# Key/value projection and compressed-page products in rounded parts, pages in units of 11

## The chip, the core and the metric

The kernel runs on one core of one Trainium2 chip. A core has TensorE (PE, matrix products; its clock is granted at one of two levels, 1.2 or 2.4 GHz), VectorE (DVE), ScalarE (ACT), GpSimd (POOL) and SyncE (SP), which here only issues the transfers. The metric is the device time of one execution in microseconds (us). The kernel before takes 2647.62 us, the median of three runs (2642.25 to 2648.58).

## What is computed

One step of a two-layer decoder for 512 prompt tokens and 8 sequences with 8 new tokens each (576 tokens). The change lies between the layers, in the key/value side that layer 1 shares, and in the blocks that it makes of the cached pages:

```python
def key_side(h):
    kv = (rms_norm(h, kv_norm) @ w_kv).reshape(B, T, 3, 2, N_KV, HEAD_DIM)   # 1024 -> 1536
    return kv[:, :, 0], kv[:, :, 1], kv[:, :, 2]       # compressed, selected, window

past_c = cache_cmp_kv[page_table].reshape(B, PAST_LEN // 16, 16, 2, N_KV, HEAD_DIM)   # 32 pages each
first = einsum('bsjcgd,cjde->bscge', seg, cmp_w[:, :16])
second = einsum('bsjcgd,cjde->bscge', seg, cmp_w[:, 16:])
blk = first[:, :nc] + second[:, 1:nc + 1] + cbias       # nc = 255 for a sequence
kc, vc = rms_norm(blk[:, :, 0], k_norm[0]), blk[:, :, 1]
```

`cmp_w` holds one 64 by 64 matrix for each of 32 positions of a key and of a value. Outputs are the new rows of the three branches, and `s_win`, a copy of the 512-row window cache of each sequence, moved by 8 rows, with the 8 new rows at its end.

## The kernel before

The program is a list of blocks that run one after the other: the RWKV layer (`rw_front`, `rw_scan`, `rw_output`), its MLP, `attention_inputs` (the block of this change), `query`, the two attentions, the second MLP. Inside a block each engine has its own written list of instructions, and goes through it strictly in order; semaphores that count finished steps (`V`, `A`, `T`, `G` for DVE, ACT, PE and POOL) hold an instruction back until its inputs are there. No scheduler reorders anything.

`attention_inputs` has two parts. First the projection: DVE and ACT form the normalised tokens (L1859 to L1877), then PE computes five token tiles by three branches, each as 8 products of 128 rows and 512 columns in plain f32 (L1819); DVE and ACT take turns at copying results out of PSUM, norm the keys of two branches, and PE turns them around. SP loads the weights, copies the window cache (L1767) and stores rows. Second the compressed pages: `NU` = 16 units of 16 pages in three buffers `raw`. For each unit PE runs 16 products of 512 columns in f32 (`products`, L1660) straight from the loaded pages, DVE and ACT (`parts`) copy the two halves of the result to `f1` and `f2`, and after every second unit, which completes a sequence, come the sums, a norm and a transposition (`blocks_vector`, `blocks_tensor`, `norms_vector`). Two PSUM tiles alternate, so that the copies of one unit run under the products of the next. POOL has nothing to do in this block.

The MLPs already compute differently, and the change uses the same helpers: `rounded` (L281) has ACT write a copy rounded to the short format fp32r, `rest` (L288) subtracts it from the whole and writes the remainder, also rounded, and PE adds three products of the parts (high by high, high by low, low by high), each as one pass in fp32r (L319). A product in plain f32 appears in the trace as two MATMUL records.

Of the kernel before, what the change touches and what calls it, by code (L numbers as in the profile page):

```python
# [154 lines left out]
SBUF_WORDS = 52600  # L155
# [51 lines left out]
class Core:  # L207


    def __init__(self, nc, ctx, plan, dram):  # L210
        self.nc, self.ctx, self.d = nc, ctx, dram
        self.sb = ctx.enter_context(nc.sbuf_tensor("kept", [P, STAGE], F32))
# [532 lines left out]
def rw_scan(c):  # L745
# [332 lines left out]
    with nc.Block() as block:  # L1078
        @block.sync
        def _(sp):  # L1080
            sp.dma_start(tri.rearrange("p k n -> p (k n)"), d["tri"]).then_inc(*loaded.more())
            for s in range(LANES):
# [155 lines left out]
def project(c, seg, src, dst, at, block0):  # L1238
# [5 lines left out]
    x = [c.r(seg, at["x"], FT, NT), c.r(seg, at["x_low"], FT, NT)]  # L1244
    w = [[c.r(seg, at[f"{n}{k}"], FT, P) for n in ("high", "low")] for k in range(2)]
# [362 lines left out]
KVM = Map(ATT_END).put("w", FT * 1536).put("kv", 5 * 1536).put("kn", 5 * 512).put("sq", 5 * 512).put("ss", 40)  # L1608


CMP = Map(ATT_END)
for _n, _k in [("xp", 2 * SEQ * 2), ("raw0", SEG * 512), ("raw1", SEG * 512), ("raw2", SEG * 512)]:
    CMP.put(_n, _k)
CMP.of.update(f1=(CMP["xp"], 4 * NSEG), root=(CMP["xp"] + 4 * NSEG, 2 * NCS))
assert CMP.at <= SBUF_WORDS and CMP["raw1"] <= KVM["kv"]
CMPX = Map(MEM["x"])
for _n, _k in [("w", 2 * 8 * P), ("pe", 32), ("f2", 4 * NSEG), ("bk", 2 * NCS), ("bv", 2 * NCS),
               ("cb", 2), ("cb2", 2)]:
    CMPX.put(_n, _k)
assert CMPX.at <= MEM["x"] + FT * NT  # L1620
NKC = NCQ + NB * NCS
HALF = NPG // 2
NU = 2 * NB


def attention_inputs(c):

    nc, V, A, T, S, d = c.nc, c.V, c.A, c.T, c.S, c.d  # L1630
    raw = [c.v(CMP[f"raw{k}"], HALF, 2, NKV, 8, 8) for k in range(3)]
    xp = c.v(CMP["xp"], 2, NKV, 8, SEQ // SEG)
    w, pe_ = c.v(CMPX["w"], 2, 8, P), c.v(CMPX["pe"], 2, SEG)
    f1, f2 = c.v(CMP["f1"], 4, NSEG), c.v(CMPX["f2"], 4, NSEG)
    bk, bv, rr = c.v(CMPX["bk"], 2 * NCS), c.v(CMPX["bv"], 2 * NCS), c.v(CMP["root"], 2 * NCS)
    cb, cb2 = c.v(CMPX["cb"], 2), c.v(CMPX["cb2"], 2)
    kct, vc = c.v(ATT["kct"], 2, NKC), c.v(ATT["vc"], 1 + 2 * NB, 256)
    got = c.load("cmp_weights_loaded")
    landed = [c.load(f"raw{k}_loaded") for k in range(3)]
    rows = [slice(0, HD), slice(HD, P)]  # L1640
    n0 = SEQ // SEG

    def columns(u):

        return (0, n0) if u < 0 else (u % 2 * P, P)

    def products(pe, u):

        src = xp if u < 0 else raw[u % 3]
        o = c.ps[2 + u % 2]  # L1650
        n = columns(u)[1]
        if u >= 0:
            pe.wait_ge(*landed[u % 3].all())
        if u >= 1:
            pe.wait_ge(*V.at("cmp", f"part{u - 2}"))
            pe.wait_ge(*A.at("cmp", f"part{u - 2}"))
        for k in range(2):
            for j in range(8):
                x = src[:, k, :, j] if u < 0 else src[:, :, k, :, j].rearrange("p n g s -> p g n s")
                mm = pe.matmul(o[:, 512 * k:512 * k + 4 * n], w[:, k, j], x, start=j == 0, stop=j == 7)  # L1660
        mm.then_inc(*T.step(f"mm{u}"))

    def parts(e, steps, copy, u, second):

        lo, n = columns(u)
        e.wait_ge(*T.at("cmp", f"mm{u}"))
        dst = f2 if second else f1
        for par in range(2):
            for k in range(2):
                src = c.ps[2 + u % 2][rows[second], 512 * k:512 * k + 4 * n].rearrange(  # L1670
                    "p (a o n) -> p a o n", o=2, n=n)[:, :, par]
                copy(dst[rows[par], 2 * k:2 * k + 2, lo:lo + n], src).then_inc(*steps.step(f"part{u}"))  # L1672

    def blocks_vector(v, b, nb, kdst, vdst):

        u = 2 * b + 1
        v.wait_ge(*V.own())
        v.wait_ge(*A.at("cmp", f"part{u}"))
        v3 = lambda t: t[:, 0:2 * nb].rearrange("p (a n) -> p a n", a=2)
        if b >= 0:  # L1680
            v.wait_ge(*T.at("cmp", f"values{b - 1}"))
# [7 lines left out]
    def norms_vector(v, b, nb, kdst, vdst):  # L1689
        v3 = lambda t: t[:, 0:2 * nb].rearrange("p (a n) -> p a n", a=2)  # L1690
        v.wait_ge(*T.at("cmp", f"norm{b}"))
        v.tensor_scalar(rr[:, 0:2 * nb], c.ps[0][:, 0:2 * nb], 1.0 / HD, EPS, ALU.mult, ALU.add).then_inc(
            *V.step(f"mean{b}"))
        v.wait_ge(*T.at("cmp", f"values{b}"))
# [4 lines left out]
        v.wait_ge(*A.at("cmp", f"root{b}"))  # L1699
# [1297 lines left out]
```

## Time and profile before

| | |
|---|---|
| median of three runs | 2647.62 us |
| the profiled execution | 2653.37 us, its span 2651.6 us |
| mean granted clock | 0.948 of full speed |
| PE busy | 2437.2 us (92%) |
| DVE / ACT / POOL busy | 1385.0 / 904.4 / 774.1 us |
| PE products of the projection (L1819) | 105.6 us busy |
| PE products of the pages (L1660) | 228.4 us busy |
| POOL between 1150 and 1520 us | nothing |

Times in the rows are from the start of the span. A busy time in a row of a group is the time in which at least one of its instructions ran, a mean is of single instructions, which overlap on PE. The first number behind a bar is the idle time of the engine just before instructions of the group.

### The profile page before, as it was taken

To read this page: it belongs to the slowest core of one execution; us is meant where nothing else is said; L and a number is where in the kernel's file an instruction comes from. 1 tells how busy PE (TensorE), PEld (TensorE's weight loads), DVE (VectorE), ACT (ScalarE), POOL (GpSimd) and SP (SyncE) were. 2 spreads that over 40 slices of the span, in tenths; PEclk is the share of its full clock that TensorE was granted. 3 is DMA by queue.
4 is the path that set the end of the run, shared out by engine and by line. 5 is a ranking of instruction groups with operands and counts; after the bars stand their busy time and mean duration, and the time that the engine had idled before them with its cause. 6 is when DMAs were issued, how large, how long until landed. Compare 5 with 4: busy or idle time off the path is not lost. (4 is left out here: it accounts for less than half of the span.)

```text
span 2651.6 us, 62243 instructions
## 1 busy us (share of the span) xinstructions
PE 2437.2 (92%) x25616; PEld 1985.1 (75%) x25616; DVE 1385.0 (52%) x2833; ACT 904.4 (34%) x2023; POOL 774.1 (29%) x460
## 2 busy tenths in 40 slices
PE   5999799986899999989999898997999978999998
PEld 3777699965799999944544385565766677999998
DVE  7216665536577773022233435774777746777600
ACT  2205344315222121110101145765888822222210
POOL 0001000110267665200000023772222204677641
PEclk8999899967899999999999987997999988999999
DMA  2121000012122223151898310005777612222231
GB/s 106 55 64 57 8 4 12 28 39 90 59 72 79 87 74 119 49 221 47 323 326 280 118 58 1 2 1 185 253 251 251 224 64 67 79 87 79 94 99 61
DMA packets 109448, 276.58 MB, mean 104 GB/s; under 512 B 13657, under 2 KB 14554, under 8 KB 107290
## 3 DMA queue, kind: packets, MB, share of 16 engines
q1 hardware_dynamic: 109210, 273.19, 30.5%
q8 instruction: 176, 2.88, 0.4%
q14 instruction: 62, 0.51, 0.1%
HBM read 264.42 MB, written 16.97 MB: 106 GB/s over the span
## 5 line engine op out<-in xcount | busy, mean ns | idle before, releaser
L319 PE MATMUL ps<-parts 128*128 128x288 f32 x6144 | 815.1, 295 | 7.4 <-POOL parts L288 7.4
L319 PEld LDWEIGHTS ps<-parts 128*128 128x128 f32 x6144 | 814.2, 188 | 8.1 <-POOL parts L288 8.1
L288 POOL TENSOR_TENSOR parts<-kept,parts 128x1024 fp32r<-128x1024 f32 (+1 forms) x120 | 320.7, 2673 | 119.5 <-ACT parts L283 112.3
L293 POOL TENSOR_TENSOR parts<-kept 128x1024 fp32r<-128x1024 f32 (+1 forms) x92 | 191.5, 2081 | 378.2 <-DMA kept<-in_wall 188.6
L1660 PE MATMUL ps<-mix,kept 128*128 128x512 f32 (+1 forms) x544 | 228.4, 579 | 0.3 <-DMA mix<-in_cmp_pool 0.3
L1660 PEld LDWEIGHTS ps<-mix,kept 128*128 128x128 f32 x544 | 101.4, 194 | 120.8 <-issue 119.7
L2292 POOL TENSOR_SCALAR mix<-mix 128x128 f32<-128x128 f32 (+3 forms) x128 | 136.7, 1087 | 71.9 <-DVE mix L2266 71.8
L288 POOL TENSOR_TENSOR query_rounded<-mix,query_rounded 128x1024 fp32r<-128x1024 f32 x8 | 16.0, 2000 | 466.8 <-ACT query_rounded L283 466.8
L2769 POOL TENSOR_TENSOR mix<-mix 128x512 f32<-128x512 f32 x64 | 67.0, 1047 | 252.7 <-ACT mix L2793 197.9
L1599 DVE TENSOR_TENSOR kept<-kept,ps 128x576 f32<-128x576 f32 x16 | 12.1, 756 | 245.9 <-PE ps L319 245.9
L702 PE MATMUL ps<-mix 128*128 128x288 f32 x512 | 126.4, 410 | 2.7 <-DVE mix L507 2.4
L1512 ACT ACTIVATE kept<-kept 128x576 f32<-128x576 f32 x44 | 30.2, 687 | 281.0 <-DVE kept L1585 281.0
L702 PEld LDWEIGHTS ps<-mix 128*128 128x128 f32 x512 | 98.1, 192 | 31.0 <-DVE mix L507 2.8
L1573 DVE TENSOR_SCALAR kept<-kept 128x512 f32<-128x512 f32 x44 | 69.1, 1570 | 84.7 <-ACT kept L1509 84.3
L283 ACT ACTIVATE parts<-kept 128x1408 fp32r<-128x1408 f32 (+1 forms) x44 | 49.6, 1127 | 186.5 <-PE ps L319 135.9
L1819 PE MATMUL ps<-mix,kept 128*128 128x512 f32 (+1 forms) x240 | 105.6, 600 | 5.3 <-DVE kept L1877 5.3
L1672 DVE COPY mix<-ps 64x256 f32<-64x256 f32 (+1 forms) x68 | 24.6, 401 | 156.4 <-PE ps L1660 155.9
L1024 ACT ACTIVATE mix<-ps 64x128 f32<-64x128 f32 (+4 forms) x180 | 58.6, 351 | 136.9 <-DVE mix L990 37.0
L1929 ACT ACTIVATE kept<-ps 64x256 f32<-64x256 f32 (+1 forms) x68 | 21.6, 367 | 208.7 <-PE ps L1660 208.3
L1819 PEld LDWEIGHTS ps<-mix,kept 128*128 128x128 f32 (+1 forms) x240 | 43.1, 181 | 64.9 <-issue 59.0
L1585 DVE SCALAR_TENSOR_TENSOR kept<-kept 128x64 f32<-128x64 f32 x88 | 89.7, 1020 | 0.0
L2518 PE MATMUL ps<-mix 128*128 128x128 f32 x576 | 84.9, 290 | 1.2 <-issue 1.2
(470 smaller groups left out, 4870.0 us busy)
## 6 DMA issues: line engine op xcount, KB each, us to landing
mix<-in_cmp_pool SPq DMA_DIRECT2D x256, 256.0 KB, 4.9
mix<-in_slc_pool SPq DMA_DIRECT2D x192, 256.0 KB, 3.7
kept<-in_wall SPq DMA_DIRECT2D x88, 512.0 KB, 3.5
mix<-in_wall SPq DMA_DIRECT2D x48, 512.0 KB, 3.5
kept<-in_wdown SPq DMA_DIRECT2D x32, 704.0 KB, 4.1
kept<-in_slc_pool SPq DMA_DIRECT2D x64, 256.0 KB, 3.8
out_s_win<-in_state_win SPq DMA_DIRECT2D x1, 8064.0 KB
mix<-in_wkv SPq DMA_DIRECT2D x8, 768.0 KB, 10.3
```

What stands on the lines that cost most here:

```text
L288: return e.tensor_tensor(low.bitcast(F32R), whole, high, ALU.subtract)
L293: e.tensor_tensor(high.bitcast(F32R), whole, c.c("one").to_broadcast([P, whole.shape[1]]), ALU.mult).then_inc(*steps.step())
L319: mm = pe.matmul(out, l[:, f, :].bitcast(F32R), m[:, first + f, a:b].bitcast(F32R), start=first + f == 0 and k == 0, stop=last and f == n ...
L702: mm = pe.matmul(c.ps[z % 2][:, o:o + b - a], ring[z % 2][:, k], xis[n][:, k, a:b], start=k == 0, stop=k == FT - 1)
L1024: copy = lambda o, x: act.activation(o, x, ACT.Copy).then_inc(*A.step(name))
L1573: v.tensor_scalar(out, gp[k][:, 0:SEQ], convw(0, m), convb(m), ALU.mult, ALU.add).then_inc(*V.step())
L1585: v.scalar_tensor_tensor(out=gs, in0=sam(gp[k], tap, TS), scalar=convw(tap, m), in1=gs, op0=ALU.mult, op1=ALU.add).then_inc(*V.step(f"conv ...
L1660: mm = pe.matmul(o[:, 512 * k:512 * k + 4 * n], w[:, k, j], x, start=j == 0, stop=j == 7)
L1819: mm = pe.matmul(bank[n % 7][0:m, :], x[:, f, t * P:t * P + m], wkv[:, f, br, :], start=f == 0, stop=f == FT - 1)
L2292: g.tensor_scalar(x, x, fac[n % 2][:, par, 0:1], None, ALU.mult).then_inc(*G.step(f"scaled{n}"))
L2518: mm = pe.matmul(spread[:, P * a:P * (a + 1)], sel[:, a], inv[n % 2], start=True, stop=True)
L2769: g.tensor_tensor(masks[n % 2].rearrange("p (a n) -> p a n", n=64), rel.unsqueeze(1).to_broadcast([P, 8, 64]), blocks[i % 2][:, 8 * ch:8 * ...
```

## The change

The projection becomes three passes, one for each branch (selected, window, compressed). A pass has 8 pieces, one for each 128 rows of the weights; a piece is loaded (256 KB, ring of four), rounded by ACT, its remainder taken by POOL, and PE then runs 5 tiles by 3 products of 512 columns in fp32r. Three pieces' parts fit at a time. The tokens are rounded by ACT, with the remainder on DVE.

The pages come in 24 units (11, 11 and 10 pages of a sequence) over four slots. A unit is split into four quarters by its contraction rows. For each quarter ACT writes the high part to one of four buffers (one for each quarter, shared by all units), then DVE (quarters 0 and 2) or POOL (quarters 1 and 3) replaces the loaded values by the remainder, in place, and PE runs 12 products of 352 (or 320) columns. The high part of a quarter can be written once PE has done with the same quarter of the unit before. The prompt's own blocks and the bias stay in f32.

The copy of the window cache is issued in `rw_scan` instead. The scratch for descriptors shrinks to 1024, which makes the room for the buffers; the other edits name memory regions anew.

```diff
-HALF = NPG // 2
-NU = 2 * NB
+UNIT_PAGES = (11, 11, 10)
+FIRST_PAGE = (0, 11, 22)
+NU = 3 * NB
...
+    def round_piece(act, z):
+        act.wait_ge(piece_got[z % 4].sem, 16 * (z // 4 + 1))
+        if z >= 3:
+            act.wait_ge(*T.at(seg, f"piece{z - 3}"))
+        rounded(act, wraw[z % 4], wpart[z % 3][0]).then_inc(*A.step(f"piece{z}"))
+    def round_quarter(act, u, q):
+        n = count(u)
+        if q == 0:
+            act.wait_ge(*filled(u))
+        if u >= 1:
+            act.wait_ge(*T.at(seg, f"quarter{u - 1}_{q}"))
+        rounded(act, raw[slot(u)][:, 0:n, q], quarter[q][:, 0:n]).then_inc(*A.step(f"high{u}_{q}"))
+    def rest_quarter(e, steps, u, q):
+        n = count(u)
+        e.wait_ge(*A.at(seg, f"high{u}_{q}"))
+        rest(e, raw[slot(u)][:, 0:n, q], quarter[q][:, 0:n], rest_of[slot(u)][:, 0:n, q]).then_inc(
+            *steps.step(f"low{u}_{q}"))
     def products(pe, u):
...
+        for q in range(4):
+            k, steps = q // 2, (V, G)[q % 2]
+            pe.wait_ge(*steps.at(seg, f"low{u}_{q}"))
+            for j in range(4):
...
+                for i, (l, r) in enumerate(((0, 0), (0, 1), (1, 0))):
+                    mm = pe.matmul(o[:, 512 * k:512 * k + 32 * n].rearrange("p (n x) -> p n x", x=32),
+                                   wj[l].bitcast(F32R), xj[r].bitcast(F32R),
...
+            mm.then_inc(*T.step(f"quarter{u}_{q}"))
+            if q == 3:
+                T.labels[f"mm{u}"] = T.n
...
     def parts(e, steps, copy, u, second):
...
+        e.wait_ge(*T.at(seg, f"mm{u}"))
...
         @block.sync
-            sp.dma_start(d["s_win"][:, 0:WIN - TS, :], d["state_win"][:, TS:, :]).then_inc(*moved.more())
...
+            sp.wait_ge(*T.at(seg, "piece23"))
+            load_unit(sp, 1)
+            store_pass(sp, 2)
...
+            for u in range(3, NU):
+                load_unit(sp, u)
+        @block.gpsimd
+            for z in range(len(pieces)):
+                g.wait_ge(*A.at(seg, f"piece{z}"))
+                rest(g, wraw[z % 4], *wpart[z % 3]).then_inc(*G.step(f"piece{z}"))
...
             for u in range(NU):
+                for q in (1, 3):
+                    rest_quarter(g, G, u, q)
         @block.tensor
+            for z, (p, f) in enumerate(pieces):
+                pe.wait_ge(*G.at(seg, f"piece{z}"))
...
+            products(pe, 0)
...
+            products(pe, 1)
+            prompt_products(pe)
...
+            for u in range(2, NU):
                 products(pe, u)
...
         @block.vector
+            for u in range(2, NU):
+                if u + 1 < NU:
+                    rest_quarter(v, V, u + 1, 0)
+                if u % 3 == 0:
+                    blocks_vector(v, u // 3 - 1)
+                parts(v, V, v.tensor_copy, u, 0)
+                if u + 1 < NU:
+                    rest_quarter(v, V, u + 1, 2)
...
+                if u % 3 == 0:
+                    norms_vector(v, u // 3 - 1)
         @block.scalar
+            for f in range(FT):
+                act.wait_ge(*V.at(seg, f"unit{f}"))
+                rounded(act, unit[f % 3], high[:, f]).then_inc(*A.step(f"high{f}"))
+            for z in range(3, 10):
+                round_piece(act, z)
...
+            for u in range(2, NU):
+                if u + 1 < NU:
+                    round_quarter(act, u + 1, 0)
+                if u % 3 == 0:
+                    act.wait_ge(*V.at(seg, f"blocks{u // 3 - 1}"))
                 parts(act, A, copy, u, 1)
-                if u % 2 == 0:
-                    root(act, u // 2 - 1, NCS if u else NCQ)
+                for q in range(1, 4):
+                    if u + 1 < NU:
+                        round_quarter(act, u + 1, q)
...
+                if u % 3 == 0:
+                    root(act, u // 3 - 1)
```

The rows of the next three fences are instructions in the order of one engine's list, with what they wait for. ACT before, two units of one sequence: the copies of a unit's second half (L1929) and the root of the norm (L1720).

```order
L1929 ACTIVATE kept<-ps 64x2x128 [waits tensor_steps,vector_steps]
L1929 ACTIVATE kept<-ps 64x2x128 x3
L1720 ACTIVATE mix<-mix 128x510 [waits vector_steps]
L1929 ACTIVATE kept<-ps 64x2x128 [waits tensor_steps]
L1929 ACTIVATE kept<-ps 64x2x128 x3
```

ACT now, two units in the middle of a sequence: `high_rounded` are the four buffers of high parts (L288 is `rounded`), `mix<-ps` the copies of the unit whose products have ended (L2116).

```order
L288 ACTIVATE high_rounded<-mix 128x1280 [waits tensor_steps,cmp_slot0_loaded]
L2116 ACTIVATE mix<-ps 64x2x88 [waits tensor_steps]
L2116 ACTIVATE mix<-ps 64x2x88 x3
L288 ACTIVATE high_rounded<-mix 128x1280 [waits tensor_steps] x3
L288 ACTIVATE high_rounded<-mix 128x1408 [waits tensor_steps,cmp_slot1_loaded]
L2116 ACTIVATE mix<-ps 64x2x80 [waits tensor_steps]
L2116 ACTIVATE mix<-ps 64x2x80 x3
L288 ACTIVATE high_rounded<-mix 128x1408 [waits tensor_steps] x3
```

One of the four roundings of the next unit stands ahead of the copies, three stand behind them. DVE now, from the end of a sequence on: `slot_rounded` is a loaded unit with its remainder (L293 is `rest`), L1810 and L1814 are the sums of a sequence, L1795 the copies of a unit's first half, L1826 to L1836 the norm.

```order
L293 TENSOR_TENSOR slot_rounded<-mix,high_rounded 128x11x128 [waits scalar_steps]
L1810 SCALAR_TENSOR_TENSOR kept<-mix 128x510 [waits scalar_steps,tensor_steps,vector_steps]
L1810 SCALAR_TENSOR_TENSOR mix<-mix 128x510
L1814 TENSOR_TENSOR mix<-kept 128x510 [waits vector_steps]
L1795 COPY mix<-ps 64x2x88 [waits tensor_steps]
L1795 COPY mix<-ps 64x2x88 x3
L293 TENSOR_TENSOR slot_rounded<-mix,high_rounded 128x11x128 [waits scalar_steps]
L1826 TENSOR_SCALAR mix<-ps 128x510 [waits tensor_steps]
L1831 COPY mix<-ps 128x256 [waits tensor_steps]
L1831 COPY mix<-ps 127x256
L1834 RECIPROCAL mix<-mix 128x510 [waits scalar_steps]
L1836 SCALAR_TENSOR_TENSOR mix<-kept,mix 128x2x255 [waits vector_steps]
```

Before, DVE's list held the same sums, copies and norm without the two remainders; POOL's list, empty in this block before, holds two remainders for each unit.

## Rows read from the trace of the kernel before

**Rows 1.** The page's busy times: us, share of the span, instructions.

```profile
PE 2437.2 (92%) x25616; PEld 1985.1 (75%) x25616; DVE 1385.0 (52%) x2833; ACT 904.4 (34%) x2023; POOL 774.1 (29%) x460
```

**Rows 2.** Stretches: length, engines' busy time (instructions), granted clock, DMA share, GB/s.

```profile
1150.00:1160.00 10.00, 5.13 (x8) 2.30 (x9) 8.66 (x12) 1.05 (x2) 0.00 (x0) 0.66 0.92 382
...
1300.00:1350.00 50.00, 49.74 (x120) 21.63 (x119) 14.14 (x23) 4.55 (x13) 0.00 (x0) 1.00 1.04 381
...
1510.00:1520.00 10.00, 2.92 (x6) 1.49 (x6) 7.58 (x11) 1.76 (x5) 0.00 (x0) 0.67 0.00 0
```

**Rows 3.** Groups by shape, 1135 to 1520 us: busy us, mean ns, idle before.

```profile
L1660 PE MATMUL ps<-mix,kept 128*128 128x512 f32 x512 | 222.1, 591 | 0.3 <-DMA mix<-in_cmp_pool 0.3
...
L1700 DVE RECIPROCAL mix<-mix 128x510 f32<-128x510 f32 x8 | 26.7, 3339 | 0.2
L1672 DVE COPY mix<-ps 64x256 f32<-64x256 f32 x64 | 23.9, 413 | 151.0 <-PE ps L1660 150.5
L1929 ACT ACTIVATE kept<-ps 64x256 f32<-64x256 f32 x64 | 20.9, 376 | 198.8 <-PE ps L1660 198.4
...
L1683 DVE SCALAR_TENSOR_TENSOR kept<-mix,kept 128x510 f32<-128x510 f32 x16 | 11.3, 748 | 0.3
...
L1949 ACT ACTIVATE mix<-ps 64x512 f32<-64x512 f32 x8 | 4.7, 593 | 0.4 <-PE ps L1828 0.2
```

**Rows 4.** In order of time, the start of the projection.

```profile
1141.02 4.13 SPq L1765 DMA_DIRECT2D mix<-in_wkv  x8
...
1153.99 5.92 DVE L1877 SCALAR_TENSOR_TENSOR kept<-kept 128x576 f32<-128x576 f32 x8
...
1154.87 20.50 PE L1819 MATMUL ps<-mix,kept 128*128 128x512 f32 x43 [5.29 <-DVE kept L1877]
```

**Rows 5.** In order of time, from the projection to the first pages.

```profile
1260.79 0.59 PE L1819 MATMUL ps<-mix,kept 128*64 128x512 f32 x1
...
1262.15 1.94 PE L1828 MATMUL ps<-kept,mix 128*128 128x128 f32 x16 [0.19 <-ACT mix L1942]
...
1266.59 5.94 PE L1837 MATMUL ps<-kept 128*128 128x2 f32 x32 [2.50 <-DVE mix L1758]
...
1278.90 0.69 ACT L1929 ACTIVATE kept<-ps 64x64 f32<-64x64 f32 x4 [9.86 <-PE ps L1660]
```

**Rows 6.** In order of time, the end of the block and the next one's first transfer.

```profile
1509.82 1.33 ACT L1929 ACTIVATE kept<-ps 64x256 f32<-64x256 f32 x4 [12.15 <-PE ps L1660]
...
1513.58 2.07 PE L1709 MATMUL ps<-mix,kept 128*128 128x510 f32 x2 [3.79 <-DVE mix L1687]
...
1521.61 0.34 SPq L2001 DMA_DIRECT2D mix<-in_wall  x1
```

**Rows 7.** In order of time, first MLP's last stage: start, length, engine, instruction, idle before.

```profile
1061.40 1.38 ACT L283 ACTIVATE parts<-kept 128x1408 fp32r<-128x1408 f32 x1 [7.36 <-PE ps L319]
1062.86 3.24 POOL L288 TENSOR_TENSOR parts<-kept,parts 128x1408 fp32r<-128x1408 f32 x1 [5.50 <-ACT parts L283]
...
1070.14 1.38 ACT L283 ACTIVATE parts<-kept 128x1408 fp32r<-128x1408 f32 x1 [7.36 <-PE ps L319]
```

**Rows 8.** In order of time, DVE and POOL at the start of the query block.

```profile
1526.18 2.00 POOL L288 TENSOR_TENSOR query_rounded<-mix,query_rounded 128x1024 fp32r<-128x1024 f32 x1 [416.38 <-ACT query_rounded L283]
1526.71 2.08 DVE L288 TENSOR_TENSOR query_rounded<-kept,query_rounded 128x576 fp32r<-128x576 f32 x1 [3.51 <-ACT query_rounded L283]
...
1529.44 0.74 DVE L288 TENSOR_TENSOR query_rounded<-kept,query_rounded 128x576 fp32r<-128x576 f32 x1
```

**Rows 9.** Remainders by L288: shortest, median, longest in ns, first and last start.

```profile
L288 DVE TENSOR_TENSOR rw_out_rounded<-mix,rw_out_rounded x8: 1218/1226/1226, 641.0 to 683.8; 128x1024 fp32r<-128x1024 f32 x8
...
L288 POOL TENSOR_TENSOR query_rounded<-mix,query_rounded x8: 1996/2002/2002, 1526.2 to 1590.6; 128x1024 fp32r<-128x1024 f32 x8
```

**Rows 10.** In order of time, DVE and POOL in the first MLP.

```profile
1010.23 7.22 POOL L288 TENSOR_TENSOR parts<-kept,parts 128x1408 fp32r<-128x1408 f32 x2 [3.25 <-ACT parts L283]
1010.80 3.56 DVE L288 TENSOR_TENSOR parts<-kept,parts 128x576 f32 x1
```

More of the change, by code:

```diff
@@ L255, in r @@
             n *= k
-        lo, t = self.parts[stage]
+        lo, t = self.parts[stage] if stage else self.kept_parts
         assert at >= lo
@@ L1607 @@
 ATT_END = ATT.at
[L1608 to L1615, printed above, removed]
+FREE_AT = ATT["gate"]
+PAGES = 11
+QUARTER = PAGES * 128
+CMP = Map(FREE_AT).put("f1", 4 * NSEG).put("f2", 4 * NSEG).put("root", 2 * NCS).put("bv", 2 * NCS)
@@ L1620 @@
 assert CMPX.at <= MEM["x"] + FT * NT
+KVX = Map(ATT["kct"]).put("high", FT * NT).put("low", (FT - 1) * NT)
+KVM = Map(KVX.at).put("low7", NT)
+for _k in range(3):
+    KVM.put(f"w_high{_k}", 512).put(f"w_low{_k}", 512)
+for _k in range(3):
+    KVM.put(f"unit{_k}", NT)
+for _k in range(4):
+    KVM.put(f"ring{_k}", 512)
+assert KVM.at <= CMP["slot1"]
+KVM.at = CMP["slot1"]
+KVM.put("kv0", 5 * 512).put("kv1", 5 * 512).put("kn0", 5 * 256).put("kn1", 5 * 256).put("sq", 5 * 256)
+KVM.put("ss0", 20).put("ss1", 20).put("w", 2 * 8 * P).put("pe", 32)
@@ L1626, in attention_inputs @@
 def attention_inputs(c):
[L1630 to L1636, printed above, removed]
+    nc, V, A, T, S, G, d = c.nc, c.V, c.A, c.T, c.S, c.G, c.d
@@ new lines, in turn_keys, with evict @@
+    def turn_keys(pe, p):
+        for k in range(2):
+            pe.wait_ge(*V.at(seg, f"normed{p}_{k}"))
+            for t, m in tiles[4 * k:4 * k + 4]:
+                for pair in range(2):
+                    mm = pe.transpose(turned_at(p, t)[:, pair, 0:m],
+                                      kn[p][0:m, t, 2 * pair:2 * pair + 2].rearrange("p g n -> p (g n)"),
+                                      c.c("ident")[0:m, 0:m])
+        mm.then_inc(*T.step(f"turned{p}"))
+    def evict(e, steps, copy, p, which):
+        for t, m in tiles:
+            if t % 2 == which:
+                if t < 2:
+                    e.wait_ge(*T.at(seg, f"piece{8 * p + 7}"))
+                    if p == 2:
+                        e.wait_ge(*stored[0].all())
+                        e.wait_ge(*G.at(seg, "values0"))
+                        e.wait_ge(*V.at(seg, "normed0_1"))
+                copy(kv[p % 2][0:m, t], own(p, t)[0:m, :]).then_inc(*steps.step(f"copied{p}"))
@@ L1904, in _ @@
[L1904 to L1906 removed]
+                if f:
+                    low(f - 1)
+            low(FT - 1)
+            for p in range(2):
+                evict(v, V, v.tensor_copy, p, 1)
+                v.wait_ge(*A.at(seg, f"copied{p}"))
+                v.wait_ge(*V.own())
+                key_squares(v, p, 0)
+                key_squares(v, p, 1)
+                key_norms(v, p, 0)
+                key_norms(v, p, 1)
+                keep_keys(v, p)
```

509 lines of the change are left out of this document (300 added, 209 removed).

## The prediction

> **What bounds the kernel now.** I read the page's busy times first, then the table of stretches around the block that changes, then its groups by shape, and last the order of time at its edges and in the MLP that already works in rounded parts. The reader is to see in the first that PE has 92% of the span [rows 1], so that what counts is when PE is fed; in the second, that PE is busy without a gap through the pages at the full clock, with transfers at up to 381 GB/s beside it [rows 2]; in the third, that the page products waited 0.3 us for data in all, while ACT idled 198.4 us and DVE 150.5 us for PE [rows 3]. So the block is bound by PE's own work, and POOL is free.
>
> The marks that the sum uses: the first projection product starts at 1154.87, 0.88 us after DVE's first scaled tokens [rows 4]; the last ends at 1261.4 (1260.79 and 0.59) [rows 5]; the last page product ends at 1509.8, and the next block issues its first transfer at 1521.6, a tail of 11.8 us [rows 6].
>
> **The change part by part.**
>
> *Price of a product.* In f32 a product of 512 columns costs 222.1 / 256 = 0.868 us (512 records, two each) [rows 3]. In rounded parts the last stage of the MLP goes from one unit to the next in 1070.14 - 1061.40 = 8.74 us [rows 7]; that unit is 11 row blocks x 3 products x 2 halves = 66 products of 288 columns, so 0.132 us each. Widths of 512 and 352 aren't in the trace. By columns they cost 0.235 and 0.162 us; if a pass costs a quarter of f32, 0.217 and 0.149. I take the middle, 0.225 and 0.155.
>
> *Projection.* 120 products in f32 go, 24 pieces x 15 x 0.225 = 81.0 us come. The first product now also waits for a rounding (0.67) and a remainder (0.74 [rows 8], the 576-column form), and starts at 1156.4. ACT rounds all eight token blocks before weight piece 3, and DVE makes one of those in 0.74 + 0.74 (5.92 / 8 [rows 4], and the remainder): eight end near 1166, piece 3 is then rounded (0.6) and its remainder taken (512 of 1408 columns of 3.24 us, 1.2), ready at 1168.9; PE has done three pieces at 1166.5 and waits 2.4. At later pieces ACT and POOL need 1.8 us against 3.4 on PE, so they stay ahead; I put 4 us for the two pass boundaries and the key turns. End: 1156.4 + 81.0 + 2.4 + 4 = 1243.8, which is 17.6 us earlier than before.
>
> *First three units.* Unit 0 is loaded and split under the last pieces. Unit 1's load is issued only behind the last piece: 11 x 256 KB at 381 GB/s [rows 2] is 7.6 us, with 2 for issue and landing 9.8. ACT then rounds quarter 0 (1.4), makes the eight prompt copies of 4.9 us in all (8 x 0.59 [rows 3], overlapped), rounds quarter 1 at 17.3, and the chain below brings unit 1's end to 27.4. The prompt's products and the bias took from 1266.6 to the copy of their result at 1278.9 before, 12 us, behind an idle stretch of PE [rows 5]; here PE comes straight from products, and I put 9. Unit 2 then ends at 43, that is 1286.8.
>
> *A middle unit.* This is the step that decides. ACT's list has the copies of unit u ahead of the roundings of quarters 1 to 3 of unit u + 1, and the copies wait for all products of u. So from that end on: four copies (20.9 / 64 = 0.33 for 256 columns, 0.3 for 176) 1.2; rounding 1.38 [rows 7]; POOL's remainder of quarter 1, 3.24 [rows 7]; DVE's of quarter 2, 1.63 (1226 ns for 1024 [rows 9], by columns with the 744 of 576); POOL's of quarter 3, 3.24; PE's last quarter 12 x 0.155 = 1.86; five hand-overs of 0.08 (1061.40 + 1.38 to 1062.86 [rows 7]) 0.35. Sum 12.9 us, of which PE works 7.4. That the three remainders stand in a row is read from the trace: beside POOL's remainder DVE's of 576 columns takes 2.08 us, ending 0.6 us after POOL, and 0.74 alone [rows 8]; in the MLP 3.56 us beside POOL's, ending 0.5 us after the first of POOL's pair (3.61 each) [rows 10], so a waiting DVE gets its turn between two of POOL's. A unit of 10 pages costs 11.7. The first unit of a sequence adds 1.4: ACT's copies wait for the two sums (0.75 each [rows 3]) on DVE, which stand behind a remainder. Units 3 to 23: 14 x 12.9 + 7 x 11.7 + 7 x 1.4 = 272.3. The root, the reciprocal (3.34 [rows 3]) and the norm hide behind POOL's two remainders; uncovered they would cost up to 6 a sequence.
>
> The Trainium skill has the rule for this, on the page "SBUF — State Buffer", section "Who interferes with whom": a VectorE instruction with two inputs in SBUF contends with a GpSimd instruction that reads SBUF, and the later one is blocked for the whole of the other. The rows above agree (2.08 against 0.74). By that rule the time is the forecast, without it that of the second rival.
>
> *POOL's price.* Its 1024-column remainder takes 2.00 us in the query block [rows 9], which would make 2.75 of 1408; the same shape in the MLP takes 3.24. I take 3.24, the row with the very shape; the other is the first rival.
>
> *Clock.* Between quarters 0 and 1 PE now idles about 4.2 us in each unit. The trace shows the granted clock down after idle stretches of 5.29 us [rows 2, 4] and 3.79 us [rows 2, 6], to the lower level, 1.2 GHz, in part of the stretch. I take half the units with one quarter at half speed, net 0.6 us of 1.86 since quarter 3 is waited for anyway: 21 x 0.3 = 6.3.
>
> *At nothing.* The window copy moves under the scan, whose PE work needs no transfer; its 16.5 MB (8 x 504 x 512 words, read and written) lay beside the projection, which didn't wait for it (uncovered, 43 us at 381 GB/s). Loads need 7.6 us of each 12.9. The smaller scratch and the renamed regions issue nothing.
>
> *Sum.* 1286.8 + 272.3 + 6.3 + 11.8 = 1577.2 against 1521.6: 55.6 us later. The profiled execution took 2653.4, so 2709; the median lies 5.8 lower, and the forecast for it is **2703 us**. Its own range, from the two prices of a product (3.2 on the projection, 0.1 a unit) and from no to a full quarter lost to the clock, is 2688 to 2730.
>
> **The rivals.** *POOL is quicker* (2.75): 0.5 us less, twice in each of 24 units, 24 us: 2679. For it speaks the query's row, against it the very shape in the MLP.
>
> *The remainders run side by side*, the other side: if POOL's and DVE's don't exclude each other on the slots, the unit is 1.2 + 1.38 + 2 x 3.24 + 1.86 + 0.35 = 11.3 (10.4 with 10 pages), 231 us in all, and sums and the first units lose their waits: 1243 + 40 + 231 + 12 = 1526, with less idle time for the clock: 2652, not slower. It decides once the sum of what stands between two units' ends is under about 10.5 us. The rows on DVE beside POOL speak against it; for it, only that no instruction of this form (in place, in four strips) has run.
>
> *The clock stays low after each gap.* Quarters 1 and 2 at half speed end at 6.1 + 2 x 3.7 = 13.5, later than the remainder of quarter 3 (10.9): 15.4 a unit, 21 x 2.5 = 52 in place of 6.3: 2749. Rows 2 and 6 speak for it, the PE work on either side of the gap against it.
>
> *The change does what its columns say*: 120 x 0.868 - 81 and 256 x 0.868 - 1152 x 0.155, 67 us less, 2580. It needs the remainders ready before PE asks, which ACT's order excludes.
>
> **How the numbers follow.** Forecast 0.52, POOL quicker 0.18, low clock 0.16, side by side 0.09, the columns 0.02, else 0.03. The range 2660 to 2755 holds the first three and leaves out 0.15 or so. About 0.3% (8 us) is what can be told from no change here: side by side mostly falls within it, the columns and a rest of it below: faster 0.06, same 0.09, slower 0.85.
>
> **What would show it.** In the profile after: the last projection product near 1244; unit ends 12.9 us apart within a sequence, POOL's remainder near 3.2 us and back to back with DVE's; PE's idle time before the page products put down to POOL and DVE, some 5 us a unit; transfers far under 381 GB/s there. It is wrong if DVE's remainders of 1.6 us run inside POOL's, if PE is busy without gaps in the pages, or if the gaps are put down to transfers.

## The result and the profile after

| | before | after |
|---|---|---|
| median of the runs | 2647.15 us (2642.25 to 2648.58) | 2720.07 us (2715.99 to 2726.7) |
| ratio | | 1.0281, interval 1.0255 to 1.0307 |
| profiled execution, its span | 2653.37, 2651.6 us | 2726.7, 2724.9 us |
| first transfer of the block | 1141.0 | 1143.9 |
| last projection product ends | 1261.4 | 1246.9 |
| third unit's copies on ACT | | 1300.9 |
| last unit's copies on ACT | 1509.8 | 1583.8 |
| first transfer of the next block | 1521.6 | 1595.3 |

The change made the kernel 2.8% slower: 73 us by the medians, 73 by the profiles. The block gains 17.4 us in its projection and loses 88 behind it. The busy times of the page, as in [rows 1]:

```profile
PE 2437.7 (89%) x26376; PEld 2140.7 (79%) x26376; DVE 1540.3 (57%) x2905; ACT 1050.6 (39%) x2184; POOL 992.5 (36%) x535
```

PE is as busy as before, in a longer span. The groups by shape in the block (busy us, mean ns of one, idle before, and what ended it) are to be read against [rows 3]:

```profile
L1765 PE MATMUL ps<-high_rounded,kept_rounded 128*128 128x352 f32 x512 | 158.6, 386 | 51.1 <-POOL slot_rounded L293 39.1 <-DVE slot_rounded L293 12.0
L293 POOL TENSOR_TENSOR slot_rounded<-mix,high_rounded 128x1408 fp32r<-128x1408 f32 x32 | 124.6, 3916 | 113.9 <-ACT high_rounded L288 113.9
L293 DVE TENSOR_TENSOR slot_rounded<-mix,high_rounded 128x1408 fp32r<-128x1408 f32 x32 | 115.6, 3627 | 62.9 <-ACT high_rounded L288 62.9
L1765 PE MATMUL ps<-slot_rounded,kept_rounded 128*128 128x352 f32 x256 | 97.5, 381 | 0.0
...
L2116 ACT ACTIVATE mix<-ps 64x176 f32<-64x176 f32 x64 | 16.6, 308 | 82.7 <-DVE mix L1814 46.0 <-PE ps L1765 32.5 <-DVE mix L1810 3.9
```

Before, the page products waited 0.3 us in all; now those of 352 columns alone wait 51.1, for POOL and DVE. POOL waits 113.9 us for ACT, and ACT waits 82.7 us before the copies of a unit's result, for PE's products and DVE's sums: each waits for another in a ring. DVE's remainder has a mean of 3627 ns where 1.63 was forecast for it alone. The order of time through one unit in the middle, the second of its sequence (start, length, engine, instruction, idle before):

```profile
1392.91 0.69 DVE L1814 TENSOR_TENSOR mix<-kept 128x510 f32<-128x510 f32 x1
...
1393.20 0.34 PE L1765 MATMUL ps<-high_rounded,kept_rounded 128*128 128x352 f32 x1
...
1393.64 1.06 ACT L2116 ACTIVATE mix<-ps 64x176 f32<-64x176 f32 x4 [7.65 <-DVE mix L1814]
1394.73 3.95 ACT L288 ACTIVATE high_rounded<-mix 128x1408 fp32r<-128x1408 f32 x3
1396.19 7.75 POOL L293 TENSOR_TENSOR slot_rounded<-mix,high_rounded 128x1408 fp32r<-128x1408 f32 x2 [6.25 <-ACT high_rounded L288]
1397.43 3.43 DVE L293 TENSOR_TENSOR slot_rounded<-mix,high_rounded 128x1408 fp32r<-128x1408 f32 x1 [2.66 <-ACT high_rounded L288]
1399.44 0.58 PE L1765 MATMUL ps<-high_rounded,kept_rounded 128*128 128x352 f32 x1 [2.05 <-POOL slot_rounded L293]
...
1407.57 1.06 ACT L2116 ACTIVATE mix<-ps 64x176 f32<-64x176 f32 x4 [4.27 <-PE ps L1765]
```

From one start of the copies to the next it is 13.93 us: copies 1.06, rounding of quarter 1 and hand-over 1.49, POOL's remainder 3.25, and then from PE's start at 1399.44 to the copies at 1407.57, 8.1 us for three quarters whose 36 products cost 6.5 at full clock. The stretches of the same unit say why (length, busy us of PE, PEld, DVE, ACT, POOL, granted clock, transfer share, GB/s):

```profile
1394.98:1397.40 2.42, 2.41 (x15) 2.08 (x13) 0.00 (x0) 2.42 (x3) 1.21 (x1) 1.00 0.45 149
1397.40:1399.44 2.04, 0.00 (x1) 0.01 (x1) 2.00 (x1) 1.28 (x2) 2.04 (x2) 1.00 0.90 296
1399.44:1400.40 0.96, 0.96 (x3) 0.96 (x4) 0.96 (x1) 0.00 (x0) 0.96 (x1) 0.56 0.88 254
1400.40:1401.40 1.00, 1.00 (x5) 1.00 (x5) 1.00 (x3) 0.00 (x0) 1.00 (x1) 0.50 1.05 342
...
1403.40:1404.40 1.00, 1.00 (x7) 1.00 (x6) 1.00 (x1) 0.00 (x0) 0.54 (x1) 1.00 1.08 404
```

PE works a quarter at 1.00, idles 2.04 us, and restarts at a granted clock of 0.50, the lower level of 1.2 GHz, for more than 3 us before it is back at 1.00. The unit ends (starts of ACT's copies) are 13.3, 12.9 and 11.9 us apart in the first whole sequence, and then 13.9, 13.9 and 13.0 in every other. In those PE idles 3.60, 2.05 and 2.92 us between quarters 0 and 1. The first units:

```profile
1260.67 1.39 ACT L288 ACTIVATE high_rounded<-mix 128x1408 fp32r<-128x1408 f32 x1 [12.18 <-DMA mix<-in_cmp_pool]
...
1287.45 0.33 PEld L1765 LDWEIGHTS ps<-high_rounded,kept_rounded 128*128 128x128 f32 x1
...
1299.56 1.39 ACT L288 ACTIVATE high_rounded<-mix 128x1408 fp32r<-128x1408 f32 x1 [13.92 <-DMA mix<-in_cmp_pool]
1300.85 0.99 ACT L2116 ACTIVATE mix<-ps 64x160 f32<-64x160 f32 x4
```

ACT waits 12.2 us for unit 1, and 13.9 for unit 3, whose load SP issues only behind the bias; the bias ends where unit 2's weights begin to load (1287.45), and 12 us later unit 3 is there. The copies of unit 2 stand in ACT's list behind that rounding.

### The profile page after: what moved, and what is told of

It is laid out like the page before. It is cut to its first block and busy times, and to the rows that moved or that the text cites. A ratio compares the mean times of both kernels' runs of the same rounds, so it can differ in the third digit from the quotient of the medians.

```text
span 2724.9 us, 64171 instructions
## 1 busy us (share of the span) xinstructions
PE 2437.7 (89%) x26376; PEld 2140.7 (79%) x26376; DVE 1540.3 (57%) x2905; ACT 1050.6 (39%) x2184; POOL 992.5 (36%) x535
## 5 line engine op out<-in xcount | busy, mean ns | idle before, releaser
L293 POOL TENSOR_TENSOR parts<-kept,parts 128x1024 fp32r<-128x1024 f32 (+1 forms) x120 | 320.1, 2668 | 118.2 <-ACT parts L288 111.0
L1765 PE MATMUL ps<-high_rounded,kept_rounded 128*128 128x352 f32 (+1 forms) x768 | 231.9, 379 | 73.7 <-POOL slot_rounded L293 58.5
L293 POOL TENSOR_TENSOR slot_rounded<-mix,high_rounded 128x1408 fp32r<-128x1408 f32 (+1 forms) x48 | 180.9, 3790 | 162.1 <-ACT high_rounded L288 162.1
L1765 PEld LDWEIGHTS ps<-high_rounded,kept_rounded 128*128 128x128 f32 x768 | 164.3, 225 | 84.1 <-POOL slot_rounded L293 66.2
L293 DVE TENSOR_TENSOR slot_rounded<-mix,high_rounded 128x1408 fp32r<-128x1408 f32 (+1 forms) x48 | 152.1, 3188 | 84.4 <-ACT high_rounded L288 84.4
L1765 PE MATMUL ps<-slot_rounded,kept_rounded 128*128 128x352 f32 (+1 forms) x384 | 143.8, 375 | 0.0
L288 ACT ACTIVATE high_rounded<-mix 128x1408 fp32r<-128x1408 f32 (+1 forms) x96 | 123.1, 1342 | 30.7 <-DMA mix<-in_cmp_pool 30.2
L288 ACT ACTIVATE parts<-kept 128x1408 fp32r<-128x1408 f32 (+1 forms) x44 | 49.6, 1128 | 192.9 <-PE ps L324 139.6
L573 POOL TENSOR_TENSOR mix<-mix 128x576 f32<-128x576 f32 x6 | 9.9, 1642 | 244.5 <-ACT mix L596 244.5
L2001 PE MATMUL ps<-kv_w_rounded,kv_x_rounded 128*128 128x512 f32 (+1 forms) x345 | 84.4, 399 | 6.9 <-DVE kv_x_rounded L293 6.9
```

What stands on the lines that cost most here:

```text
L288: return act.activation(high.bitcast(F32R), whole, ACT.Copy)
L293: return e.tensor_tensor(low.bitcast(F32R), whole, high, ALU.subtract)
L1765: mm = pe.matmul(o[:, 512 * k:512 * k + 32 * n].rearrange("p (n x) -> p n x", x=32), wj[l].bitcast(F32R), xj[r].bitcast(F32R), start=q % 2 ...
L2001: mm = pe.matmul(own(p, t)[0:m, :], xs[l].bitcast(F32R), wpart[z % 3][r].bitcast(F32R), start=f == 0 and k == 0, stop=f == FT - 1 and k == 2)
```

## The experiments

All were run beside the kernel before, whose median was 2646 to 2648 us each time; ratios are to it. Differences are between medians.

**Order of ACT's list.**

```diff
-                parts(act, A, copy, u, 1)
                 for q in range(1, 4):
+                    if q == 3:
+                        parts(act, A, copy, u, 1)
                     if u + 1 < NU:
                         round_quarter(act, u + 1, q)
```

> ACT's list is changed alone: the roundings of quarters 1 and 2 of the next unit stand ahead of the copies of a unit, the rounding of quarter 3 behind them. Theory (the order of ACT's list makes the unit as long as a chain copies 1.06 + rounding 1.38 + POOL's remainder 3.24 + three quarters on PE): the rounding and the remainder of quarter 1 then run under PE's quarters 2 and 3, and a unit falls from 13.5 us to between PE's own 8.8 (48 products of 0.181) and the 9.7 that two remainders on POOL (3.24) and two on DVE (1.63) need one after the other, with sums some 10 us; 21 units of 3 to 3.5 us less are 63 to 75 us: 2645 to 2657 us. Rival (the remainders' mutual exclusion itself bounds the unit, in whatever order): about 12.9 us a unit, 2707 or more.

Measured: 2678.61 us, ratio 1.0127 (1.0109 to 1.0145), 41.5 below the changed kernel. The direction of the theory, not its size. ACT's copies no longer mark the ends of the products, since two roundings stand ahead of them (2.7 us after PE in the first row of copies below). PE's last products end 8.7, 11.9 and 13.6 us apart in the last four sequences, with 11.4 to 12.6 for the third unit in the ones before. In order of time, the first unit of a sequence and the two behind it:

```profile
1403.28 0.34 PE L1765 MATMUL ps<-slot_rounded,kept_rounded 128*128 128x352 f32 x1
...
1411.61 0.34 PE L1765 MATMUL ps<-high_rounded,kept_rounded 128*128 128x352 f32 x1
1412.84 1.12 PE L1849 MATMUL ps<-mix,kept 128*128 128x510 f32 x2 [0.89 <-DVE mix L1814]
...
1414.67 1.04 ACT L2116 ACTIVATE mix<-ps 64x176 f32<-64x176 f32 x4
...
1419.54 3.34 DVE L1834 RECIPROCAL mix<-mix 128x510 f32<-128x510 f32 x1
...
1422.92 2.47 DVE L1836 SCALAR_TENSOR_TENSOR mix<-kept,mix 128x510 f32<-128x510 f32 x1
1423.85 1.06 ACT L2116 ACTIVATE mix<-ps 64x176 f32<-64x176 f32 x4 [0.82 <-PE ps L1765]
...
1425.31 1.48 DVE L293 TENSOR_TENSOR slot_rounded<-mix,high_rounded 128x1280 fp32r<-128x1280 f32 x1
```

In the first unit 46 products follow each other in 8.33 us, 0.181 each, without a gap: there the order was the whole cause. The second waits for the sums (0.89) and for the products of the norm. And DVE's norm (3.34 and 2.47) now stands ahead of the first remainder of the third unit, which starts 1.5 us after PE has ended; PE idles 3.13 us, and the granted clock is 0.50 from 1427 to 1431. The third unit gives its gain back. The 2.47 is itself a price of POOL's remainder, which runs beside it from 1421.93 to 1424.84: in the changed kernel the same instruction takes 0.75.

**Products that fill the wait.**

```diff
+FILL = 12
...
             mm.then_inc(*T.step(f"quarter{u}_{q}"))
+            if q == 0 and u >= 3:
+                for j in range(FILL):
+                    pe.matmul(c.ps[0][:, 512:864], w_parts[0][:, j * P:(j + 1) * P].bitcast(F32R),
+                              w_parts[0][:, 0:352].bitcast(F32R), start=True, stop=True)
```

> From unit 3 on PE runs 12 more products of 352 columns, of constant parts into an unused half bank, between quarters 0 and 1, where it otherwise waits 2.05 us for POOL; their results are not used. Theory (the wait lets the granted clock fall to 0.50, and quarter 1 then takes 3.5 us in place of 2.2): the clock stays at 1.00, quarter 1 takes 2.2, a unit loses 1.0 to 1.3 us: 21 units give 21 to 27 us, 2693 to 2699 us. Rival (quarter 1 at half speed is hidden behind the remainder of quarter 3): the time stays at 2720, or rises by up to 5 us since the 12 products are 2.2 us long.

Measured: 2704.7 us, ratio 1.0217 (1.0196 to 1.0237), 15.4 below the changed kernel, where 21 to 27 were expected. Stretches across the end of the fill and quarter 1:

```profile
1419.80:1421.80 2.00, 2.00 (x13) 1.76 (x11) 0.26 (x1) 2.00 (x3) 1.50 (x1) 1.00 1.01 296
1421.80:1423.80 2.00, 0.29 (x2) 0.23 (x2) 2.00 (x1) 2.00 (x2) 2.00 (x2) 1.00 0.91 323
1423.80:1425.80 2.00, 2.00 (x12) 2.00 (x12) 2.00 (x2) 0.26 (x1) 2.00 (x1) 1.00 1.06 382
```

With more work on PE the kernel is faster: the clock stays at 1.00 behind the rest of the wait (1.71 us), and the unit ends are 13.2, 13.0 and 11.9 apart, 38.1 a sequence in place of 40.8. The clock's share is 0.9 us a unit, a little under the theory, and the first whole sequence had none of it to give back (38.0 in the changed kernel too); the rival is out. In one unit of the later sequences the clock still fell to 0.50, behind a wait of 1.71 us like the others, and the unit end came 14.0 after the one before.

**All remainders on DVE.**

```diff
-            k, steps = q // 2, (V, G)[q % 2]
+            k, steps = q // 2, V
...
-                if u + 1 < NU:
-                    rest_quarter(v, V, u + 1, 2)
+                for q in range(1, 4):
+                    if u + 1 < NU:
+                        rest_quarter(v, V, u + 1, q)
```

> All four remainders of a unit on DVE, none on POOL; the order of ACT's list as in the changed kernel. Theory (POOL's remainder of 3.24 us and its exclusion of DVE's stand in the chain): the chain becomes copies 1.06 + rounding 1.38 + DVE's remainder 1.63 + three quarters of 2.18 + hand-overs 0.3 = 10.9 us against 13.5, 21 x 2.6 = 55 us less, and some 5 us in the first units: 2660 us; no remainder of DVE is then longer than 1.65 us. Rival (two engines share the remainders, and DVE alone, with 6.5 us of remainders, 1.2 of copies and 8 us of sums and norm a sequence, is the bound): 13 us or more in the first unit of a sequence, 2700 us or more.

Measured: 2688.7 us, ratio 1.0168 (1.0145 to 1.0191), 31.4 below the changed kernel, about half of what the theory said. Shortest, median and longest ns of the remainders, first of the changed kernel, then of this one:

```profile
L293 DVE TENSOR_TENSOR slot_rounded<-mix,high_rounded x47: 1484/3429/4616, 1239.9 to 1574.4; 128x1408 fp32r<-128x1408 f32 x31, 128x1280 fp32r<-128x1280 f32 x16
```

```profile
L293 DVE TENSOR_TENSOR slot_rounded<-mix,high_rounded x95: 1484/1619/1627, 1239.3 to 1547.1; 128x1408 fp32r<-128x1408 f32 x63, 128x1280 fp32r<-128x1280 f32 x32
```

Without POOL's remainders none of DVE's is longer than 1627 ns; with them the median was 3429. One engine alone is quicker than the two. The second unit of a sequence takes 11.01 (10.9 expected); of the others all but two take 12.3 to 13.8. Before a third unit PE waits 3.2 us for DVE, as above with the norm ahead of the first remainder.

**The window copy back in the projection.**

```diff
-            sp.dma_start(d["s_win"][:, 0:WIN - TS, :], d["state_win"][:, TS:, :]).then_inc(*stored.more())
...
+                if z == 3:
+                    sp.dma_start(d["s_win"][:, 0:WIN - TS, :], d["state_win"][:, TS:, :]).then_inc(*moved.more())
                 if z == 7:
```

> The copy of the window cache is issued in the projection again, behind the fourth weight piece, and not in the scan; all else as changed. Theory (its transfers at the start of the scan are why the granted clock rose to 1.00 only at 310 us in place of 305, 2 to 3 us upstream of the block): the block starts 2 to 3 us earlier, and the weight pieces, 256 KB in 3.4 us, leave the queues room: 2717 us. Rival 1 (the rise of the clock varies by itself): 2720. Rival 2 (16.5 MB beside the pieces make ACT wait for them): up to 43 us more in the projection, 2760.

Measured: 2734.37 us, ratio 1.0328 (1.0308 to 1.0347), 14.3 above the changed kernel. The projection's products as a group, first of the changed kernel, then of this one:

```profile
L2001 PE MATMUL ps<-kv_w_rounded,kv_x_rounded 128*128 128x512 f32 (+1 forms) x345 | 84.4, 399 | 6.9 <-DVE kv_x_rounded L293 6.9
```

```profile
L2004 PE MATMUL ps<-kv_w_rounded,kv_x_rounded 128*128 128x512 f32 (+1 forms) x345 | 86.4, 406 | 22.4 <-POOL kv_w_rounded L293 15.5 <-DVE kv_x_rounded L293 6.9
```

The block starts at 1141.02 again, 2.9 us earlier than in the changed kernel's profile, with nothing else changed ahead of it: it is the copy that makes it start later. The theory's reason falls: the granted clock is 0.50 between 305 and 310 us without the copy too. In the projection the copy now holds up the small pieces, which PE waits 15.5 us for: the second rival, at a third of its bound. In the kernel before, the weights came in eight transfers ahead of the copy, and the products waited for no transfer.

**Plain pages.** The diff shows the products; roundings and remainders of the pages are gone, and the weights of the pages are loaded whole.

```diff
-                xj = [quarter[q][:, 0:n, cols], rest_of[slot(u)][:, 0:n, q, cols]]
-                for i, (l, r) in enumerate(((0, 0), (0, 1), (1, 0))):
...
+                mm = pe.matmul(o[:, 512 * k:512 * k + 32 * n].rearrange("p (n x) -> p n x", x=32),
+                               w[:, k, 4 * (q % 2) + j], raw[slot(u)][:, 0:n, q, 32 * j:32 * (j + 1)],
```

> The changed kernel with the page products in plain f32: no rounding and no remainder of a page unit, 16 products of 352 or 320 columns for a unit straight from the four slots; the projection in rounded parts, the window copy and all orders stay as changed. Theory (the projection gains its 17.4 us, all of the loss is the page units): the page products cost what they cost before (0.868 us for 512 columns, so 9.55 us a unit of 11, 222 us in all) without a gap, the window copy takes back 2.9: 2630 to 2636 us, faster than both kernels. Rival (units of 11 pages over four slots, with the load of the third unit issued late, are themselves slow): gaps put down to transfers at the units' starts, 2645 us or more.

Measured: 2636.82 us, ratio 0.996 (0.9944 to 0.9976), 83.3 below the changed kernel, and less than 1 us over the theory's range. The group of its products:

```profile
L1758 PE MATMUL ps<-mix,kept 128*128 128x352 f32 x512 | 158.1, 465 | 3.2 <-DMA mix<-in_cmp_pool 2.5 <-DVE mix L1788 0.6
```

They wait 3.2 us in all. The whole loss was in the page units, and there was little to win in them: from last product to last product a unit of 11 pages that nothing delays is 9.7 us here, and 8.7 at its best in rounded parts, in the run with ACT's order.

**The two remedies together**, with the copies of both halves on ACT:

```diff
-                parts(act, A, copy, u, 1)
                 for q in range(1, 4):
+                    if q == 3:
+                        parts(act, A, copy, u, 0)
+                        parts(act, A, copy, u, 1)
```

> All remainders of the pages on DVE, ACT's roundings of quarters 1 and 2 ahead of the copies, and from unit 2 on both halves' copies on ACT. Theory (what bounds a unit is then PE's own 8.7 us, with 1.7 a sequence for the norm's products, or DVE's four remainders of 1.63 and 8 us of sums and norm a sequence, 9.2): 9.3 us a unit in place of 13.5, 21 x 4.2 = 88 us less than the changed kernel, 2625 to 2640 us. Rival (waits between ACT and DVE in a row, and the clock that falls with them, stay): units of 11 us as with the remainders on DVE alone, 2660 us or more.

Measured: 2678.29 us, ratio 1.0125 (1.0107 to 1.0143): no better than the order alone. The theory fails.

```profile
1452.90 3.34 DVE L1833 RECIPROCAL mix<-mix 128x510 f32<-128x510 f32 x1
1456.28 0.75 DVE L1835 SCALAR_TENSOR_TENSOR mix<-kept,mix 128x510 f32<-128x510 f32 x1
...
1456.94 5.69 DVE L293 TENSOR_TENSOR slot_rounded<-mix,high_rounded 128x1280 fp32r<-128x1280 f32 x4
...
1458.58 0.61 PE L1764 MATMUL ps<-high_rounded,kept_rounded 128*128 128x320 f32 x1 [3.87 <-ACT mix L2114]
```

It took DVE's load as a sum (9.2 us a unit), but the norm falls in one piece ahead of the next unit's first remainder; PE waits 3.87 us and restarts at 0.50. The row names ACT, whose copies end about when the first remainder does (1456.40 + 2.14 against 1456.94 and some 1.5); by the kernel PE waits there for the remainder and for copies two units back. PE's last products end 8.7, 10.5 and 13.3 to 14.4 us apart, much as with the order alone.

**The prompt ahead of unit 1.**

The lists of ACT and DVE are put in the same order; the diff shows PE's:

```diff
-            products(pe, 1)
             pe.wait_ge(*got.all())
             pe.wait_ge(*A.at(seg, "segments"))
             prompt_products(pe)
...
             mm.then_inc(*T.step("bias"))
+            products(pe, 1)
```

> Order of the first units alone: the prompt's copies on ACT, its products and the bias on PE stand ahead of unit 1 in place of behind it. Theory (of the 11 us by which the first three units came later than forecast, most is that the load of unit 3 waits for the bias, which stands behind unit 1, whose own load lands late): the bias ends some 15 us earlier, the load of unit 3 is issued then, unit 2's copies no longer wait behind the rounding of unit 3, and the block ends 8 to 12 us earlier: 2708 to 2712 us. Rival (the first units are bound by the remainders, not by loads): within 3 us of 2720.

Measured: 2713.99 us, ratio 1.0259 (1.0238 to 1.0281), 6.1 below the changed kernel. The rounding of unit 3:

```profile
1287.89 1.40 ACT L288 ACTIVATE high_rounded<-mix 128x1408 fp32r<-128x1408 f32 x1
```

It waits for nothing now (13.92 in the changed kernel), and unit 3 ends 8.0 us earlier in the block; 6.9 are left at the block's end. The theory holds, a little smaller.

**Plain pages with the prompt first** (the two edits above in one kernel).

> The two edits together: page products in plain f32, and the prompt's copies, products and bias ahead of unit 1. Theory (in f32 too, unit 1's load and the load of unit 3 behind the bias leave PE idle some 6 us): 3 to 6 us below the kernel with plain pages alone, 2625 to 2631 us. Rival (in f32 the loads are ahead of PE anyway): the same as with plain pages alone.

Measured: 2638.23 us, ratio 0.9969 (0.9956 to 0.9981), against 0.9944 to 0.9976 without the order: no difference. In f32 the late load isn't what ends last; in the two profiles the block takes 370.0 us with the order and 365.5 without.

**Page columns in one strip**, on the kernel with all remainders on DVE. The columns come in another order then, and the remainder's product reads the high part again:

```diff
-                xj = [quarter[q][:, 0:n, cols], rest_of[slot(u)][:, 0:n, q, cols]]
+                flat = quarter[q][:, 0:n].rearrange("p n x -> p (n x)")
+                xj = [flat[:, 32 * n * j:32 * n * (j + 1)]] * 2
```

> Against the kernel with all remainders on DVE, where PE's three last quarters stand in the chain of a unit: the moving operand of a page product is 352 (or 320) columns in one strip of the high part, in place of 11 (or 10) strips of 32, and the remainder's products read the high part a second time, so the output is not the reference's. Theory (the strips make a product of 352 columns 0.181 us where one strip takes 0.160, as the fill products showed): the pitch falls to 0.160, 36 products of a unit's chain save 0.75 us, 21 units some 13 to 16 us: 2673 to 2676 us. Rival (0.181 is the price of the width and of the weight load, 0.19 us recorded): pitch and time as before, 2689 us.

Measured: 2681.81 us, ratio 1.0131 (1.0107 to 1.0156), 6.9 below its base; the two intervals overlap, so the time alone tells little. Shortest, median and longest ns of the products, first of the base, then of this one:

```profile
L1765 PE MATMUL ps<-high_rounded,kept_rounded x768: 325/345/664, 1246.4 to 1553.6; 128*128 128x352 f32 x128, 128*128 128x320 f32 x64
```

```profile
L1766 PE MATMUL ps<-high_rounded,kept_rounded x1152: 307/326/662, 1245.4 to 1543.3; 128*128 128x352 f32 x128, 128*128 128x320 f32 x64
```

The strips cost 18 to 19 ns of each product, and the unit that nothing else delays falls from 11.01 to 10.37, of 0.75 us expected. The theory holds for the product. Before a third unit PE now waits 3.8 us for DVE in place of 3.2, and there the gain of the second is lost.

**Plain pages, the window copy in the prompt's attention.**

```diff
+        @block.sync
+        def _(sp):
+            moved = c.load("window_moved")
+            sp.dma_start(c.d["s_win"][:, 0:WIN - TS, :], c.d["state_win"][:, TS:, :]).then_inc(*moved.more())
+            sp.wait_ge(*moved.all())
```

> The kernel with plain pages, and the window copy moved out of the scan to the start of the prompt's attention, where 0.01 of the transfer engines' time is used. Theory (the copy costs the scan 2 to 5 us wherever the trace has it there, and nothing beside work that loads nothing): the block starts at 1141 us again, the attention is no longer than before, 2632 to 2635 us against 2637. Rival (the transfers disturb the attention as they did the scan): 2637 us as with plain pages alone.

Measured: 2632.59 us, ratio 0.9938 (0.9922 to 0.9954), the fastest of all, 15 us below the kernel before and inside the theory's range. It is 4.2 us below plain pages alone, with intervals that overlap, so the time doesn't rule out the rival. Its marks:

```profile
1139.05 26.04 SPq L1931 DMA_DIRECT2D mix<-in_wkv  x8
...
1504.23 0.34 SPq L2175 DMA_DIRECT2D mix<-in_wall  x1
```

The block takes 365.2 us from its first transfer to the next block's, 15.4 less than before (1141.02 to 1521.61 in [rows 4, 6]). It starts 7.1 us earlier than in the profile of plain pages alone, and 3.6 of them are gone again behind the block, where the other profiles take 1120 to 1130 us; whether by the copy is not shown.

## Why the prediction was right, step by step

It was right in sign and nearly in size: 2720 lies in the range, 17 us over the forecast of 2703. By its own account, 1577.2 was forecast for the end of the block and 1595.3 came, 18.1 later: 2.9 upstream, 0.2 projection, 11.0 first three units, 4.4 the other 21, and 0.3 less for the tail.

*The projection* ended 17.4 us earlier within the block, 17.6 were forecast, but its smaller terms came otherwise and cancelled, which is luck. The price was nearly right: at the full clock nine products take 2.06 us, 0.229 each, where 0.225 was taken:

```profile
1243.53 0.40 PE L2001 MATMUL ps<-kv_w_rounded 128*128 128x512 f32 x1
...
1245.59 0.39 PE L2001 MATMUL ps<-kv_w_rounded 128*128 128x512 f32 x1
```

The wait of 2.4 us at piece 3 didn't come: the group waited 6.9 in all, before its first product. In its place the first ten products ran at the lower clock (granted 0.50 from 1159.3 to 1163.7), 0.43 us each, which costs 2.0. Of the 4 us for pass boundaries and key turns 2.5 came, for the turns. *The page product* lies above its bounds (0.149 to 0.162). Four rounds of three products in 2.18 us, 0.182 each, at the full clock:

```profile
1252.89 0.35 PE L1765 MATMUL ps<-slot_rounded,kept_rounded 128*128 128x352 f32 x1
...
1255.07 0.35 PE L1765 MATMUL ps<-slot_rounded,kept_rounded 128*128 128x352 f32 x1
```

The bounds came from operands in one strip; the strips explain the difference to the upper one. With 0.545 us for three products against 0.597 in f32 (0.868 by columns; 0.607 in the run with plain pages, 9.71 us for 16) the change couldn't have won more than about a tenth of the page products even with every wait hidden.

*The middle unit*, the step that decides, was right in its chain: 12.9 for a unit of 11 pages and 11.7 for one of 10 were forecast, 13.0 and 11.9 came with the clock held by fill. The 1.4 for the first unit of a sequence was wrong: 14.3 forecast, 13.2 with the fill, and in the changed kernel 13.91 against 13.93 for the second. DVE's sums end at 1393.60 and PE's last product at 1393.54, so ACT's copies wait for both alike. That ACT's order and POOL's remainder make the chain is shown by the runs that take one of them away (41.5 and 31.4 us). That the remainders exclude each other is shown by DVE's 3429 against 1619 ns. The rule cited from the Trainium skill, page "SBUF — State Buffer", section "Who interferes with whom", agrees with these rows. The rival "side by side" is out. POOL's price was the one taken, 3.2 alone (3.25 in the unit above); "POOL is quicker" is out.

*The clock* was the term mis-sized: 0.3 us a unit forecast, 0.9 by the fill. I let half of the units lose it, on the ground that quarter 3 is waited for anyway. In fact every unit from the second sequence on restarts at 0.50, and PE then reaches quarter 3 only after POOL's last remainder has ended (1396.19 + 7.75 = 1403.94), so that the loss is on the path. The chain is then copies, rounding, one remainder, three quarters; the other two remainders lie beside it. Over the block the clock took 16 us (six sequences of 40.8 in place of 38.1) where 6.3 were forecast, and the 1.4 that didn't come gave 6 of these 10 back (38.1 a sequence with the fill, 38.9 forecast): that the 21 units are off by 4.4 alone is in part luck. The stretch before quarter 1, put at 4.2 us, was 2.05 to 3.60. The rival "low clock" had the mechanism, with quarter 2 slow as well, and so came out too long (15.4 against 13.9).

*The first units* hold most of the miss. Unit 1 was rounded 13.8 us after the projection (9.8 forecast). And the text put 9 us for the prompt and the bias and went on to a steady unit, without naming what stands behind the bias in SP's queue: the load of unit 3. The order with the prompt first gives 8 of the 11 back at that place.

*At nothing* was wrong for the window copy: under the scan, whose PE work loads nothing, it cost 2.9 us; the block starts at 1139.1 to 1141.0 in the three profiles where the copy isn't in the scan, and at 1142.5 to 1147.0 in the nine where it is. The loss lies in the scan's first part: from its first transfer to its first load of a state are 158.7 to 160.6 us in the three and 162.0 to 166.9 in the nine, so that 2.9 is one pair out of a spread. By what the transfers slow the scan was not found; the clock isn't it.

## What to carry to other kernels

Ask of cheaper products what prepares them, and on which engine's list: here the projection, with POOL free for the remainders and its parts ready ahead, gained 17 us, and the pages, whose parts were prepared in a chain with the copies, lost 88. Where an engine's list mixes draining one unit with preparing the next, put the preparing first, and look for the longest single piece of other work (here the norm) on that list, not for its sum. Count a wait of two microseconds on PE at what comes after it as well: here 0.9 us a unit. Where the order of a list is changed, read the ends of the work itself, not those of what is copied after it.

## What the runs showed of the hardware

PE's granted clock fell to 0.50 behind idle stretches of 2.05 us, unit after unit, shorter than the 3.79 and 5.29 of [rows 2, 4, 6], and useless products in that stretch made the kernel 15 us faster. The length of the stretch alone doesn't decide: with the fill the clock stayed at 1.00 behind 1.71 us in most sequences and fell behind the same 1.71 in one. DVE alone needs 6.5 us for four remainders of 1408 (1619 ns each), while two on DVE and two on POOL (3.2 us) are 9.7, since they go one after the other; the run with DVE alone was 31.4 us faster. The same holds for another instruction of DVE's with two inputs: the norm's last took 2.47 us beside POOL's remainder and 0.75 without. A moving operand in strips of 32 columns makes a product of 352 some 19 ns longer than one strip.
